# Moving one turned sum and two products of an up-projection from VectorE to GpSimd, and reordering VectorE's and ScalarE's work around them

**Trace summary.** The page is one execution under the profiler, slowest core; times in us unless marked ns, Lnnn a source line. Parts: engine busy times, 40 slices in busy tenths (PEclk is TensorE's granted clock), DMA queues, the critical chain, the costliest instruction groups (busy, mean ns, idle before and its releaser), DMA issues.

```text
span 3249.7 us, 41580 instructions
## 1 busy us (share of the span) xinstructions
PE 3108.7 (96%) x15015; PEld 2551.1 (79%) x15015; DVE 2162.2 (67%) x3025; ACT 1417.7 (44%) x2717; POOL 1696.7 (52%) x1248
## 2 busy tenths in 40 slices
PE   7988899899999999999999999989999999999998
PEld 4875587678887888788887878878987888887876
DVE  6779662899997133866668781168836866667854
ACT  4147462655553123443434551058724443334543
POOL 3310347666556767645545552344367545545563
PEclk9989999999999999999999999999999999999999
DMA  5534435422423543243336344546442343345443
GB/s 204 127 126 129 132 77 181 144 86 78 129 85 117 196 153 104 85 136 104 98 134 213 110 146 137 182 126 161 115 181 66 115 135 104 98 162 185 141 145 130
DMA packets 338054, 428.48 MB, mean 132 GB/s; under 512 B 62167, under 2 KB 234394, under 8 KB 337092
## 3 DMA queue, kind: packets, MB, share of 16 engines
q1 hardware_dynamic: 261368, 259.81, 27.3%
q10 hardware_dynamic: 71532, 148.90, 12.4%
q0 software_dynamic: 4960, 17.22, 1.7%
HBM read 321.12 MB, written 111.05 MB: 133 GB/s over the span
## 4 chain that ended last, share of the span: by engine, by line
PE 78%; DVE 9%; issue 4%; POOL 3%; ACT 3%; DMA 2%; SPq 1%; ACTq 0%; POOLq 0%; DVEq 0%
PE PS L970 69%; PE PS L2940 3%; PE PS L2957 1%; PE PS L2924 1%; PE PS L897 1%; POOL w_lo L297 1%; DVE pt L826 1%; POOL dg_ab L3116 1%; DMA w_raw<-w_out 0%; DVE dwl L1880 0%; DVE px L834 0%; PE PS L2588 0%; DVE ss L1320 0%; DMA wr12a<-ffn_w_down 0%; DVE h_lo L964 0%
## 5 line engine op out<-in xcount | busy, mean ns | idle before, releaser
L1341 POOL TENSOR_TENSOR sl<-ss,sh 128x512 fp32r<-128x512 f32 x300 | 451.9, 1513 | 510.0 <-ACT sh L1332 510.0
L297 POOL TENSOR_TENSOR w_lo<-w_raw,w_hi 128x512 fp32r<-128x512 f32 (+1 forms) x284 | 402.2, 1447 | 9.4
L1624 DVE TENSOR_TENSOR cset<-cset,PS 128x512 f32<-128x512 f32 x354 | 231.8, 682 | 250.7 <-PE PS L970 250.4
L970 PE MATMUL PS<-h_hi,sh 128*128 128x512 f32 x960 | 373.7, 389 | 0.6 <-issue 0.3
L970 PE MATMUL PS<-h_lo,sh 128*128 128x512 f32 x960 | 373.5, 389 | 0.0
L970 PE MATMUL PS<-h_hi,sl 128*128 128x512 f32 x960 | 373.5, 389 | 0.0
L293 POOL CAST w_hi<-w_raw 128x2048 fp32r<-128x2048 f32 x71 | 143.7, 2024 | 428.7 <-DMA w_raw<-w_in 161.1
L1332 ACT ACTIVATE sh<-ss 128x512 fp32r<-128x512 f32 x300 | 189.0, 631 | 340.1 <-DVE ss L1320 329.5
L1846 POOL TENSOR_TENSOR dal<-dar,dah 128x512 fp32r<-128x512 f32 x154 | 237.4, 1551 | 188.3 <-ACT dah L1840 185.8
L1320 DVE TENSOR_TENSOR ss<-sr 128x512 f32<-128x512 f32 x300 | 316.0, 1054 | 1.1 <-PE PS L970 1.1
L970 PE MATMUL PS<-x_hi,sh 128*128 128x512 f32 x720 | 281.7, 391 | 14.7 <-DVE x_lo L1312 7.1
(11 more groups left out here) (412 smaller groups left out, 7330.9 us busy)
## 6 DMA issues: line engine op xcount, KB each, us to landing
sr<-ffn_w_gu SPq DMA_DIRECT2D x80, 512.0 KB, 5.0
dar<-sd SPq DMA_DIRECT2D x154, 256.0 KB, 2.7
w_raw<-w_down SPq DMA_DIRECT2D x44, 512.0 KB, 4.3
sd<-st_odd ACTq DMA_DIRECT2D x22, 1024.0 KB, 4.5
xs<-px ACTq DMA_DIRECT2D x40, 512.0 KB, 2.9
sr<-w_up SPq DMA_DIRECT2D x40, 512.0 KB, 5.1
w_raw<-w_out SPq DMA_DIRECT2D x32, 512.0 KB, 4.6
w_raw<-w_in SPq DMA_DIRECT2D x28, 512.0 KB, 6.1
```

The costliest lines, as they stand in the source:

```text
L297: op = e.tensor_tensor(w_lo[b][:, s], w_raw[b][:, s], w_hi[b][:, s].bitcast(F32), ALU.subtract)
L970: mm = e.matmul(o, a[ai], b[bi], start=start and first, stop=stop and end, skip_group_check=shared)
L1341: e.tensor_tensor(s.lo[p][:], src, s.hi[p][:].bitcast(F32), ALU.subtract).then_inc(S("s_op"), 1)
L1624: e.tensor_tensor(out, out, PS[:, b, :], op).then_inc(S("s_ev"), 1)
```

**Old kernel.**

| what | before |
| --- | --- |
| median of 3 runs | 3256.84 us (3255.87 to 3257.34) |
| the profiled execution | 3251.52 us, span 3249.7 us |
| TensorE busy | 3108.7 us, 96% of the span |
| VectorE busy | 2162.2 us, 67% |
| ScalarE busy | 1417.7 us, 44% |
| GpSimd busy | 1696.7 us, 52% |
| mean granted clock of TensorE | 0.985 |

**Task.**

```
def dwconv3(h, w, b):
    hp = jnp.pad(h, ((0, 0), (1, 1), (0, 0)))
    return hp[:, :-2] * w[0] + hp[:, 1:-1] * w[1] + hp[:, 2:] * w[2] + b

# in first_block:
h = rms_norm(x, g_pre_ffn[l]) * (1.0 + sc_f) + sh_f
up = dwconv3(h @ w_up[l], conv_w[l], conv_b[l])
gate, val = jnp.split(up, 2, axis=-1)
y = (jax.nn.gelu(gate) * val) @ w_down[l]
x = x + gt_f * rms_norm(y, g_post_ffn[l])
# second_block holds two more up-projections (silu, no convolution)
```

**Change tried.** For the convolution (`f` = 0) alone, the sum `x_raw[0] + x_tmp[2]` and the products of both whole units go from VectorE's list to GpSimd's. On VectorE the low part of the fourth turned sum comes ahead of the last weight sum and of whole unit 1's value taps, and the first quarter unit's gate taps come behind all of its evictions and the next unit's weight sums. On ScalarE two high parts of weights are taken ahead of the work beside them, and for the first quarter unit two more are taken ahead of its gelu. `XP(f)` and `XS(f)` replace the constants 21 and 9 per up-projection in the counts of the semaphores; the remaining hunks, left out, make only this replacement. The other two up-projections keep their order.

```diff
@@ -1261,10 +1261,12 @@
                 e.wait_ge(S("ht_lo"), 16 * n + 9 + k)
                 e.wait_ge(S("ht_f"), 16 * n + 9 + k)
                 e.tensor_tensor(x_tmp[2][:, k, :], hi[:, k, :].bitcast(F32), lo[:, k, :].bitcast(F32), ALU.add).then_inc(S("x_p"), 1)
+            if not f:
+                turned_sum12_pool(e)
 
         def turned_sums_dve(e, f):
 
-            n, c0, p0 = NORM_OF[f], 9 * f, XP * f
+            n, c0, p0 = NORM_OF[f], XS(f), XP(f)
             for h in range(2):
                 e.wait_ge(S(f"x_st{h}"), 64 * n)
             e.wait_ge(S("ht_lo"), 16 * n + 16)
@@ -1281,24 +1283,44 @@
                 whole_taps_dve(e, 0, 0)
             e.wait_ge(S("x_p"), p0 + 21)
             e.tensor_tensor(x_sum[2][:], x_tmp[2][:], x_t22[:], ALU.subtract).then_inc(S("x_sums"), 1)
-            e.tensor_tensor(x_raw[0][:], x_raw[0][:], x_tmp[2][:], ALU.add).then_inc(S("x_sums"), 1)
             if f:
+                e.tensor_tensor(x_raw[0][:], x_raw[0][:], x_tmp[2][:], ALU.add).then_inc(S("x_sums"), 1)
                 turned_low_dve(e, f, 0)
             weight_sum_dve(e, f, 0, 3)
 
+        def turned_sum12_pool(e):
+
+            e.wait_ge(S("x_p"), 21)
+            e.wait_ge(S("x_sums"), 2)
+            e.tensor_tensor(x_raw[0][:], x_raw[0][:], x_tmp[2][:], ALU.add).then_inc(S("x_p"), 1)
+
+        def whole_out_pool(e, i):
+
+            a = cset[i][:, 0].rearrange("p h n -> p (h n)")
+            e.wait_ge(S("f_gelu"), i + 1)
+            e.wait_ge(S("f_tap"), taps(0, i) + 4)
+            e.tensor_tensor(a, act1[:], a, ALU.mult).then_inc(S("f_out"), 1)
+
         def turned_sum11_dve(e, f):
 
-            e.wait_ge(S("x_p"), XP * f + 12)
-            e.wait_ge(S("x_sums"), 9 * f + 1)
+            e.wait_ge(S("x_p"), XP(f) + 12)
+            e.wait_ge(S("x_sums"), XS(f) + 1)
             e.tensor_tensor(x_raw[1][:], x_raw[1][:], x_t22[:], ALU.add).then_inc(S("x_sums"), 1)
 
-        XP = 21
-        TURNED = ((0, 2, 2), (2, 6, 4), (4, 3, 7), (6, 6, 4))
+        def XP(f):
+            return 21 * f + (1 if f else 0)
+
+        def XS(f):
+            return 9 * f - (1 if f else 0)
+
+        TURNED = ((0, 2, 2), (2, 5, 4), (4, 3, 7), (6, 5, 4))
 
         def turned_high_act(e, f, i):
 
             p, need0, need = TURNED[i]
-            e.wait_ge(S("x_sums"), 9 * f + (need if f else need0))
+            e.wait_ge(S("x_sums"), XS(f) + (need if f else need0))
+            if i == 1 and not f:
+                e.wait_ge(S("x_p"), 22)
             if i > 1:
                 e.wait_ge(S("w_used"), G_UP[f] + 2)
             src = x_sum[p] if i < 2 else x_raw[3 - i]
@@ -1339,6 +1361,11 @@
                     e.wait_ge(S("s_hi"), 7 * (f * SN + c) + NS * (f // 2) + p + 1)
                     src = s.sum[p][:] if p in SUMS else s.part(c, *PLAIN[p])
                     e.tensor_tensor(s.lo[p][:], src, s.hi[p][:].bitcast(F32), ALU.subtract).then_inc(S("s_op"), 1)
+                    if c == 0 and not f:
+                        if p == 3:
+                            whole_out_pool(e, 0)
+                        elif p == 6:
+                            whole_out_pool(e, 1)
 
         def up_pe(e, f):
             g0, n = G_UP[f], NORM_OF[f]
@@ -1357,18 +1384,18 @@
                         if p == 0:
                             e.wait_ge(*((S("f_act"), 2 * FT + 1 + FT * (f - 1)) if f else (S("f_tap"), 2)))
-                            e.wait_ge(S("x_sums"), 9 * f + (5 if f else 4))
+                            e.wait_ge(S("x_sums"), XS(f) + (5 if f else 4))
...
                         elif p == 2:
                             e.wait_ge(*((S("f_out"), 3 + FT * f) if f else (S("f_tap"), 4)))
-                            e.wait_ge(S("x_sums"), 9 * f + (6 if f else 7))
+                            e.wait_ge(S("x_sums"), XS(f) + 6)
                         elif p == 4:
-                            e.wait_ge(S("x_sums"), 9 * f + 8)
+                            e.wait_ge(S("x_sums"), XS(f) + (8 if f else 7))
...
@@ -1461,13 +1488,8 @@
 
             o = 4 * i + 2
             a = cset[i][:, 0].rearrange("p h n -> p (h n)")
-            if f:
-                e.wait_ge(S("f_act"), 2 * FT + 1 + FT * (f - 1) + i)
-                e.tensor_tensor(a, act1[:], PSr[:, o * 512:(o + 2) * 512], ALU.mult).then_inc(S("f_out"), 1)
-                return
-            e.wait_ge(S("f_gelu"), i + 1)
-            e.wait_ge(S("f_tap"), taps(f, i) + 4)
-            e.tensor_tensor(a, act1[:], a, ALU.mult).then_inc(S("f_out"), 1)
+            e.wait_ge(S("f_act"), 2 * FT + 1 + FT * (f - 1) + i)
+            e.tensor_tensor(a, act1[:], PSr[:, o * 512:(o + 2) * 512], ALU.mult).then_inc(S("f_out"), 1)
 
         def copies_act(e, f, i):
 
@@ -1524,8 +1546,8 @@
                 turned_high_act(e, f, 2)
             else:
                 turned_high_act(e, f, 2)
+                weight_high(e, f, 0, 4)
                 whole_act(e, f, 1)
-                weight_high(e, f, 0, 4)
             if f:
                 value_copies_act(e, f, CL)
                 weight_high(e, f, 0, 5)
@@ -1535,8 +1557,8 @@
                 a_store_act(e, f, 0)
             else:
                 a_store_act(e, f, 0)
+                weight_high(e, f, 0, 5)
                 copies_act(e, f, CL)
-                weight_high(e, f, 0, 5)
                 turned_high_act(e, f, 3)
                 whole_gelu_act(e, 1)
                 weight_high(e, f, 0, 6)
@@ -1570,10 +1592,14 @@
                 else:
                     e.wait_ge(S("f_out"), i + 2)
                     e.activation(act1[:], gate, ACT.Identity, scale=one_of(i, 1, 0), bias=bias_of(i, 0)).then_inc(S("f_act"), 1)
+                    if i == CL:
+                        ahead(4)
+                        ahead(5)
                     e.wait_ge(S("f_tap"), taps(f, i) + 2)
                     e.activation(act1[:], act1[:], ACT.Gelu_apprx_tanh).then_inc(S("f_gelu"), 1)
-                ahead(4)
-                ahead(5)
+                if f or i > CL:
+                    ahead(4)
+                    ahead(5)
                 if i == FT - 1 and not f:
                     e.wait_ge(S("a_ld0"), 16 * (f + 1))
                     e.wait_ge(S("s_pd"), 7 * n + 6)
@@ -1606,15 +1632,13 @@
             else:
                 whole_taps_dve(e, 0, 1)
                 turned_low_dve(e, f, 1)
-                whole_out_dve(e, f, 0)
                 weight_sum_dve(e, f, 0, 4)
                 turned_low_dve(e, f, 2)
                 weight_sum_dve(e, f, 0, 5)
                 whole_taps_dve(e, 1, 0)
+                turned_low_dve(e, f, 3)
+                weight_sum_dve(e, f, 0, 6)
                 whole_taps_dve(e, 1, 1)
-                weight_sum_dve(e, f, 0, 6)
-                turned_low_dve(e, f, 3)
-                whole_out_dve(e, f, 1)
             for i in range(CL, FT):
                 c = i - CL
                 n = f * SN + c
@@ -1644,7 +1668,7 @@
                 e.wait_ge(S("s_ev"), 6 * n + 2)
                 evict(gt[:, 0], 1, ALU.add)
                 ahead(4)
-                if not f:
+                if not f and i > CL:
                     e.wait_ge(S("f_act"), 2 * i + 1)
                     conv_dve(e, act1, gate, i, 0, taps(f, i))
                 e.wait_ge(S("s_pd"), 7 * n + 6)
@@ -1657,6 +1681,9 @@
                 e.wait_ge(S("s_ev"), 6 * n + 5)
                 evict(s[:, 1, 1], 2, ALU.add)
                 ahead(6)
+                if not f and i == CL:
+                    e.wait_ge(S("f_act"), 2 * i + 1)
+                    conv_dve(e, act1, gate, i, 0, taps(f, i))
                 if i == FT - 1 and f:
                     seven_step_dve(e, f, 2)
                 if f:
```

More of the change, by code:

```diff
@@ L1238, in turned_sums_pool @@
         def turned_sums_pool(e, f):
-            n, x0 = NORM_OF[f], XP * f
+            n, x0 = NORM_OF[f], XP(f)
             e.wait_ge(S("ht_lo"), 16 * n + 8)
@@ L1359, in up_pe @@
                             e.wait_ge(*((S("f_act"), 2 * FT + 1 + FT * (f - 1)) if f else (S("f_tap"), 2)))
-                            e.wait_ge(S("x_sums"), 9 * f + (5 if f else 4))
+                            e.wait_ge(S("x_sums"), XS(f) + (5 if f else 4))
                         elif p == 1:
-                            e.wait_ge(S("x_p"), XP * f + 17)
+                            e.wait_ge(S("x_p"), XP(f) + 17)
                         elif p == 2:
                             e.wait_ge(*((S("f_out"), 3 + FT * f) if f else (S("f_tap"), 4)))
-                            e.wait_ge(S("x_sums"), 9 * f + (6 if f else 7))
+                            e.wait_ge(S("x_sums"), XS(f) + 6)
                         elif p == 4:
-                            e.wait_ge(S("x_sums"), 9 * f + 8)
+                            e.wait_ge(S("x_sums"), XS(f) + (8 if f else 7))
                         elif p == 5:
@@ L1370, in up_pe @@
                         elif p == 6:
-                            e.wait_ge(S("x_sums"), 9 * f + 9)
+                            e.wait_ge(S("x_sums"), XS(f + 1))
```

(4 more changed lines are left out.)

**Forecast.** VectorE's list was taken to bound the up-projection's start up to about 662 us: 8.5 us back, about 4 lost at the first low part, 3 later in the chain, 1.5 gained, so 3255.3 us, range 3250.0 to 3260.0.

**After the run.** About level: a run takes 0.19% more time than it did.

| what | before | after |
| --- | --- | --- |
| median of 20 runs each | 3257.09 us (3250.89 to 3264.23) | 3263.10 us (3257.22 to 3268.56) |
| ratio to before, 95% interval | | 1.0019 (1.0013 to 1.0025) |
| span of the profiled execution | 3249.7 us | 3264.1 us |
| VectorE busy | 2162.2 us | 2166.5 us |
| GpSimd busy | 1696.7 us | 1705.7 us |

What follows compares the result with a forecast made beforehand.

Steps and rivals of the forecast that it cites:

- The work on VectorE ahead of the first quarter units bounds the stage, and no more than 11 us can come back: Convolution's up-projection up to about 662 us: TensorE waits in VectorE's list; at most about 11 us back, 0.3%.
- 5.8 us leave VectorE's list, and a price is paid by GpSimd alone: VectorE loses a sum of 2.28 us and products of 1.21 and 2.30; GpSimd's sum takes 5 to 11 us.
- TensorE begins the first quarter unit about 3.5 us later: GpSimd's sum delays the first low parts; TensorE, which starts at 624.6, would begin near 628: about 4 us lost.
- The low part that ended the 5.11 us wait comes 2 to 3 us sooner: Third turned sum's low part on VectorE, which ends TensorE's first wait, comes some 2 to 3 us sooner.
- Product 0 ends where it ended before: On GpSimd product 0 takes 2.6 to 4 us, ending near 636.5 (before 636.28); the chain behind begins no sooner.
- 3 us are lost later in the chain; product 1 stands ahead of the next unit's low parts: Behind gelu, product 0, store and copies: 3 us lost; product 1 on GpSimd precedes the next unit's low parts.
- 8.5 us of waits come back: TensorE's waits of 5.11 us (third sum's low part) and 3.43 us (first quarter unit's last eviction) come back.
- It would be slower if TensorE started 7 us late: 3264 us: GpSimd's sum at the shared rate throughout, products too: TensorE starts 7 us late, regains nothing, 3264 us; slower 0.05.

**Why the prediction was wrong.**

The change made the kernel slower, 3263.1 us against 3257.1 (ratio 1.0019, 1.0013 to 1.0025), while 3255.3 us had been forecast, no measurable change, with a range up to 3260.0 us. The up-projection with the convolution, measured by itself in the traces, took 673.1 us instead of 666.9. All of these 6.2 us were lost within its first three quarter units.

**The main cause.** All three parts of the change together, the products and the sum on GpSimd and the new orders on VectorE and ScalarE, made product 1 (gelu(gate) times the value of whole unit 1) end 7.0 us later, and the second quarter unit waits for it. TensorE can start the second quarter unit only when product 1 is done: ScalarE issues that product's store ahead of the next unit's high parts. In all eight kernels, the changed one, the one before and six between them, that unit started 2.7 to 2.9 us behind the end of product 1. With the change product 1 ended 49.24 us behind the start of VectorE's first turned sum instead of 42.21, and so the second quarter unit started 7.3 us later. The wait of 3.43 us ahead of that unit's third product, which the change did remove, gave a part back (the third unit started 5.0 us later), and a wait of 0.95 us and slower matmuls in the third unit brought the loss to 6.2 us.

Undone step by step, the loss at the start of the last quarter unit was 6.2 us with all of the change, 4.1 with the sum given back to VectorE, 4.2 with the gate taps back in place as well, 0.9 with only the products on GpSimd, 0 before. So the new orders on VectorE and ScalarE cost 3.3 us, the sum on GpSimd 2.1, the products there 0.9. Product 1's end moved by 2.8 us with the products, by another 2.05 with the orders and by 2.2 with the sum: the first of these was mostly taken up by the wait of 3.43 us that went, and what came on top was lost. These shares come from one trace for each kernel; the whole times don't separate them (with the sum and the gate taps put back the kernel took 1.0007 of the time before, with only the products on GpSimd 1.0008). They also hold for this sequence of steps alone, as what comes first uses up that wait: with the sum still on GpSimd, the gate taps put back saved 1.0 us, and the products given back to VectorE saved nothing (0.7 us worse). In that last kernel product 1 ended 2.6 us sooner, but a second gate stood behind it: ScalarE's copies of the second quarter unit come behind the first one's gelu, which waited 5.53 us for the gate taps in their new place, and TensorE waited 3.33 us for the copies. The sum alone on GpSimd, with all orders as before, was not tried.

Point by point:

- *The work on VectorE ahead of the first quarter units bounds the stage, and no more than 11 us can come back.* Half borne out: of the six waits after the change VectorE ends three, 6.4 of 12.55 us. The bound was not tested, as nothing came back.
- *5.8 us leave VectorE's list, and a price is paid by GpSimd alone.* **This step failed first.** The sum was put at 5 to 11 us of GpSimd's time, and it took 4.96 us, but VectorE paid too: its low part, which reads two tensors of SBUF, took 6.72 us instead of 2.28 and ended its own length behind the sum. The 2.28 us that were moved away came back as 4.44 us of standing still. That the instruction as a whole does it is shown by the sum in four instructions: the low part took 3.38 us and the sum 7.41. The Trainium skill, page "SBUF — State Buffer", says the same: a VectorE instruction with two SBUF inputs contends with a GpSimd instruction that reads SBUF (section "Who interferes with whom"), and whichever starts first has the shared pair of ports for the whole instruction (section "SBUF: two separate sides"). The trace agrees, with the 4.44 us. Product 0 did the same to a weight sum, 2.88 us instead of 0.68, so the 1.21 us moved there came back as 2.2. The trace of the kernel before had shown VectorE's part of the price: the prediction read GpSimd's sum of 11.63 us (606.79 to 618.42 us) as a slower rate of GpSimd beside VectorE, but in the same time three sums of VectorE took 3.16 to 3.38 us each, where one of the same size took 2.28 us with GpSimd idle:

```profile
607.51 3.16 DVE L1271 TENSOR_TENSOR x_t<-h_hi,h_lo 128x2048 f32<-128x2048 f32 x1
610.71 3.27 DVE L1274 TENSOR_TENSOR x_sum<-x_raw,x_t 128x2048 f32<-128x2048 f32 x1
613.90 3.38 DVE L1293 TENSOR_TENSOR x_raw<-x_raw,x_t 128x2048 f32<-128x2048 f32 x1
```

- *TensorE begins the first quarter unit about 3.5 us later.* Right in size, 3.65 us (20.72 against 17.07 us behind the first turned sum), but not by the way that was forecast: it waited for VectorE's gate taps of whole unit 0, which the held low part had pushed back. GpSimd's low part of a weight was done at 631.16 us, 1.5 us ahead of TensorE's start at 632.65. The size was luck in part, as it also went with the lower end alone of the 5 to 11 us.
- *The low part that ended the 5.11 us wait comes 2 to 3 us sooner.* It came 2.2 us later (TensorE went on at 29.97 us behind the first turned sum instead of 27.78): 4.44 us more for the held low part, less the 2.28 us of the sum that had left the list. The wait shrank to 1.93 us only because TensorE arrived later.
- *Product 0 ends where it ended before.* It ended 3.3 us later (32.08 against 28.77 us behind the first turned sum), as it started 1.2 us later, behind a later gelu, and GpSimd took 3.32 us for it where VectorE took 1.21. The forecast end, with 2.6 to 4 us on GpSimd, needed a start 1.2 to 2.6 us sooner than before, and no row gave one.
- *3 us are lost later in the chain; product 1 stands ahead of the next unit's low parts.* The place was right, the price was not worked out, and here most was lost: the prediction left out that the change put the value taps, for which product 1 waits, behind the fourth turned sum's low part and the last weight sum. VectorE waited 1.93 us for that sum's high part with the value taps (2.6 us of work) standing behind it. With only the products on GpSimd and the old orders, the value taps were done in that time, and product 1 ended 2.05 us sooner than with the new orders and the sum and gate taps put back. The three edits of the orders that differ there, one on VectorE and two on ScalarE, were not tried one by one; that it is the value taps that delay product 1 is read from the rows.
- *8.5 us of waits come back.* The two waits gave back 6.6 us (5.11 to 1.93, and 3.43), but the waits up to the last quarter unit summed to 12.55 us instead of 9.48, and another 3.1 us (6.2 less these 3.1) were slower matmuls: the granted clock was 0.84 to 0.94 in all five stretches of 10 us from 625 to 675 us, where before it was back at 1.00 from 645 us on.
- *It would be slower if TensorE started 7 us late: 3264 us.* Close in time, but by another way: the sum took 4.96 us and not the 11 of that case, and TensorE started 3.65 us late and lost the rest at the second and third unit.

**What to carry to other kernels.**

Work moved from VectorE to GpSimd is not gone from VectorE while both read SBUF: add to VectorE's list what one GpSimd instruction lasts, wherever an instruction with two SBUF inputs can meet it, and consider cutting a long GpSimd instruction that can be met (here the sum in four instructions gave 1.6 us back at the last unit, though GpSimd then took longer for it). When work moves or changes its order, follow the next buffer's or unit's gate through every list that it stands in (here taps, product, the issue of a store, high part, low part), and price that chain's end rather than the waits that are to go. A list that idles for a late input should have independent work ahead of that input, as the value taps were before.

**What the runs showed of the hardware.**

- VectorE's wait for GpSimd is not shown as idle time but inside the duration of its instruction: 6.72 us for work of 2.28, with VectorE 9.96 us busy in a stretch of 10 in which it completed 4 instructions.
- Not every instruction of VectorE is held: beside GpSimd's low part of a weight (627.85 to 631.16 us after the change), the gate taps at 629.96 us, which read one wide input from PSUM and one from SBUF, took 1.27 us, and the value taps of the same form at 636.30 us, with GpSimd idle, took 1.27 us too.
- Waits of TensorE of about equal length had different sequels. Behind 3.43 us before, the matmuls took 0.47 and then 0.40 us, and the granted clock from 655 to 675 us was 1.00. Behind 3.21 us after the change they took 0.80 and then 0.63 us, with a granted clock of 0.89 from 665 to 675 us; behind 3.52 us, the first wait of the stage there, 0.47, 0.50 and then 0.63 us for 3 us. So the length of a wait alone does not tell whether slow matmuls follow; what does is open.
